# The expert queries projected with tokens as the output rows, and turned afterwards

## What was changed

A query panel was computed by feature: four output blocks, each of eight matmuls with a 128x128 block of the weights held and the 128 tokens of hT moving. It is now computed by token: eight matmuls with a block of hT held and 512 columns of the weights moving. ScalarE copies the result to a new buffer PQT, TensorE transposes its four blocks, and ScalarE copies those to PQ, where the scores read them as before. ScalarE's copy of the panel comes two beats earlier in its schedule than its copy did, and its copy of the turned keys one beat earlier. The panel loses the two beats of background that stood in its middle.

```diff
     for j in range(PAIRS):
-        out += [("keys", j), ("score_q", j)]
+        out += [("keys", j), ("qt", j), ("score_q", j)]
...
-        b |= {("query", j): at, ("query_take", j): at + 5, ("score_q", j): at + 6, ("score_take", j): at + 7}
+        b |= {("query", j): at, ("query_take", j): at + 3, ("query_turn", j): at + 4, ("score_q", j): at + 6, ("score_take", j): at + 7}
...
+        PQT = [cut(7168 + PANEL * i, PANEL) for i in range(2)]
...
                 for j in range(PAIRS):
-                    panel((T, "query", j), B["query", j], True)
+                    panel((T, "query", j), B["query", j], False)
                     if j == 0:
                         pe.wait_ge(keys_in, due(keys_in, 16))
                     turn_to((T, "keys", j), [KEYS[:, 4 * j + i, :] for i in range(4)])
+                    at(B["query_turn", j])
+                    taken_pp(T, "query", j)
+                    turn_to((T, "qt", j), [PQT[j % 2][:, i * P:(i + 1) * P] for i in range(4)])
                     at(B["score_q", j])
-                    taken_pp(T, "query", j)
                     taken_tp(T, "keys", j)
+                    taken_tp(T, "qt", j)
...
-                    at(B["query", j] + 3)
+                    at(B["query", j] + 2)
                     to_features((T, "keys", j), KEYST[:, quads, :])
                     at(B["query_take", j])
                     ps, free = take(T, "query", j)
-                    act.activation(PQ[:, quads, :].rearrange("p c s -> p (c s)"), ps, ACT.Copy).then_inc(free, 1)
+                    act.activation(PQT[j % 2], ps, ACT.Copy).then_inc(free, 1)
+                    at(B["query_turn", j] + 1)
+                    to_features((T, "qt", j), PQ[:, quads, :])
```

## The program it belongs to

```python
def _peer_ffn(h, w_q, sub_keys, u, v):
    ht = h.reshape(T, D)
    qh = (ht @ w_q).reshape(T, PK_HEADS, 2, PK_DQ // 2)      # 1024 -> 2048 = 16 blocks of 128
    s = jnp.einsum('thcd,hcnd->thcn', qh, sub_keys, preferred_element_type=F32)
    s_a, i_a = lax.top_k(s[:, :, 0], PK_TOPK)
    s_b, i_b = lax.top_k(s[:, :, 1], PK_TOPK)
    ...
    top_s, sel = lax.top_k(cand_s, PK_TOPK)                  # 8 heads x 16 experts of each token
    gate = jax.nn.softmax(top_s, axis=-1).astype(h.dtype)
    ...
        act = jax.nn.gelu(jnp.einsum('td,thkd->thk', hb, u[ib]), approximate=False)
        return jnp.einsum('thk,thkd->td', gb * act, v[ib])
```

## The kernel as it stood

| | |
|---|---|
| time, median of 3 runs | 3535.53 us (3532.17 to 3535.86) |
| the profiled execution's own time, its span | 3529.78 us, 3527.9 us |
| busy: TensorE, VectorE, GpSimd, ScalarE | 77%, 68%, 58%, 20% of the span |
| mean granted TensorE clock | 0.899 |
| moved by DMA | 1353.23 MB, at a mean of 384 GB/s |

### Profiler output for the unedited kernel

One profiled execution on the slowest core, in us unless ns is written; L12 is line 12 of the kernel. 1 busy time (PEld: TensorE's weight loads), 2 busy tenths in 40 slices (PEclk: granted clock), 3 DMA queues, 4 the chain that ended last, 5 costly groups with the idle time before them and its releaser, 6 DMA issues.

```text
span 3527.9 us, 29457 instructions
## 1 busy us (share of the span) xinstructions
PE 2715.2 (77%) x9449; PEld 1480.0 (42%) x9449; DVE 2408.9 (68%) x5053; ACT 703.6 (20%) x1436; POOL 2044.6 (58%) x2062
## 2 busy tenths in 40 slices
PE   7668788678877887787876888877878687883668
PEld 5564344334533345443354433544435443441223
DVE  3489856886569765784557835577966688668764
ACT  2122212222112221111111111122221122210111
POOL 0055755657565674755547546464764747647776
PEclk9789989898998999899998899998989899997889
DMA  7299999999999999999999999999999999989999
GB/s 272 84 366 402 409 400 372 404 404 409 398 394 402 406 403 402 392 401 403 405 397 360 401 402 406 398 363 401 407 402 392 384 401 409 401 317 401 397 409 369
DMA packets 431095, 1353.23 MB, mean 384 GB/s; under 512 B 35376, under 2 KB 35616, under 8 KB 430944
## 3 DMA queue, kind: packets, MB, share of 16 engines
q0 software_dynamic: 295280, 1074.26, 77.6%
q1 hardware_dynamic: 129712, 262.22, 19.7%
q10 hardware_dynamic: 5952, 14.88, 1.3%
HBM read 1350.17 MB, written 1.05 MB: 383 GB/s over the span
## 4 chain that ended last, share of the span: by engine, by line
DMA 39%; PE 26%; DVE 16%; POOL 12%; issue 6%; ACT 1%; DVEq 0%; SPq 0%; PEldq 0%; ACTq 0%; POOLq 0%
DMA ring<-in_pk_v,idx 24%; POOL ring L544 12%; PE VA L565 10%; PE PP L626 8%; DMA wring<-in_hg_w_in 7%; DVE ring L1137 5%; PE PP L632 4%; DMA ring<-in_pk_u,idx 4%; DMA wring<-in_rt_w_in 2%; PE PP L701 2%; DMA wring<-in_rt_w_out 1%; DMA wring<-in_pk_w_q 1%; PE PP L809 1%; DVE acc L1143 1%; DVE nidx L1408 1%
## 5 line engine op out<-in xcount | busy, mean ns | idle before, releaser
L565 PE MATMUL VA<-ring,diag 128*128 128x512 f32 x3072 | 1559.2, 650 | 483.4 <-DMA ring<-in_pk_v,idx 480.8
L1137 DVE CUSTOM_DVE_ANT_0 ring<-ring,HP 128x1024 f32<-128x1024 f32 x1024 | 1229.8, 1218 | 561.3 <-DMA ring<-in_pk_u,idx 547.0
L544 POOL DMA_INDIRECT ring<-in_pk_v,idx x1024 | 1026.9, 1003 | 886.2 <-PE VA L565 439.6
L544 POOL DMA_INDIRECT ring<-in_pk_u,idx x1024 | 1011.8, 988 | 581.2 <-issue 260.3
L565 PEld LDWEIGHTS VA<-ring,diag 128*128 128x128 f32 x3072 | 590.3, 204 | 1296.9 <-DMA ring<-in_pk_v,idx 668.3
L626 PE MATMUL PP<-hT,wring 128*128 128x128 f32 x3584 | 454.2, 291 | 102.0 <-DMA wring<-in_hg_w_in 55.7
L626 PEld LDWEIGHTS PP<-hT,wring 128*128 128x128 f32 x3584 | 449.3, 207 | 137.7 <-DMA wring<-in_hg_w_in 49.9
L876 ACT ACTIVATE diag<-ident,act_v 128x128 f32<-128x128 f32 x768 | 277.2, 394 | 933.1 <-PE VA L565 722.9
L1143 DVE SCALAR_TENSOR_TENSOR acc<-ring,act_v,acc 128x1024 f32<-128x1024 f32 x256 | 328.6, 1284 | 195.9 <-DMA ring<-in_pk_v,idx 188.7
L632 PE MATMUL PP<-wring,hT 128*128 128x512 f32 x800 | 374.2, 624 | 54.2 <-DMA wring<-in_hg_w_in 26.9
L632 PEld LDWEIGHTS PP<-wring,hT 128*128 128x128 f32 x800 | 159.4, 202 | 268.4 <-issue 194.7
(11 more groups left out here) (206 smaller groups left out, 1665.8 us busy)
## 6 DMA issues: line engine op xcount, KB each, us to landing
wring<-in_hg_w_in SPq DMA_DIRECT2D x32, 2048.0 KB, 19.7
wring<-in_pk_w_q SPq DMA_DIRECT2D x32, 2048.0 KB, 20.4
wring<-in_rt_w_in SPq DMA_DIRECT2D x24, 2048.0 KB, 20.4
wring<-in_at_w_in SPq DMA_DIRECT2D x18, 2048.0 KB, 20.4
wring<-in_hg_w_out SPq DMA_DIRECT2D x8, 2048.0 KB, 22.1
ring<-in_pk_u,idx POOLq DMA_INDIRECT x1024, 14.1
ring<-in_pk_v,idx POOLq DMA_INDIRECT x1024, 14.2
wring<-in_rt_w_out SPq DMA_DIRECT2D x8, 2048.0 KB, 20.3
```

Of the source, the lines that this page charges most:

```text
L544: pool.indirect_dma_start(ring[:, r, :], None, src, bass.IndirectOffsetOnAxis(ap=idx[:, turn % TILES, n:n + 1], axis=0), element_offset=tu ...
L565: last = pe.matmul(VA[:, c * PANEL:(c + 1) * PANEL], diag[:, (done - 1) % DIAGS, :], ring[:, beat % RING, c * PANEL:(c + 1) * PANEL], star ...
L1137: dve.tensor_tensor_reduce(ring[:, r, :], ring[:, r, :], HP[:, :], 1.0, 0.0, ALU.mult, ALU.add, act_v[:, t, n:n + 1]).then_inc(u_used, 1)
```

## On the chip

The kernel needs nearly the same time, 0.25% more.

| | before | after |
|---|---|---|
| time, median of 17 runs each | 3532.17 us (3529.25 to 3539.32) | 3542.2 us (3536.46 to 3547.65) |
| ratio after to before, 95% interval | | 1.0025 [1.0017, 1.0032] |
| span of the profiled execution | 3527.9 us | 3537.6 us |
| TensorE busy, weight loads busy | 2715.2 us, 1480.0 us | 2719.0 us, 1354.9 us |
| ScalarE busy | 703.6 us | 722.4 us |

The 17 runs of before include the three shown with its profile. The kernel became slower by 8.8 us; by the interval, by 6.0 to 11.3 us. TensorE is not less busy than before, although 91 us less was forecast. (The difference of 4 us means nothing: a second profile of the kernel before had 2707.3 us.)

What follows compares the result with a forecast made beforehand. The prediction took DMA, not TensorE, to bound most of the span where the change acts. It summed 6 to 7 us in turn 0 and about 15 us later to about 21 us saved: 3514 us, range 3492 to 3534.

Steps and rivals of the forecast that it cites:

- Step 1: Query panels: eight 512-column matmuls take 3.86 us against 7.31 us before, giving back 3.45 us a pair.
- Step 2: Each query pair: four added transposes, 0.60 us, and one more pass through ScalarE, at most 1.17 us.
- Step 3: Queries of turn 0, no background: about 1.7 us net gained a pair, 6 to 7 us for four.
- Step 4: Query stages of turns 1 to 7: earlier last score wins 1 to 4 us a turn, about 15 us.
- The rival that was named: Turns 1 to 7: extra ScalarE trip delays 28 pairs, a third exposed, +17 us, 3552 us; slower overall: 0.08.

## Afterwards

### Why the prediction was wrong

**The main cause.** For each pair of heads the change replaces 32 matmuls of 128 moving columns by 8 of 512. That is 4096 columns both times, so TensorE's work stays the same: such a panel took 7.31 us before and 7.03 us after, and TensorE was busy for 2715.2 us before (2707.3 us in a second profile) and 2719.0 us after. What is new is the turning: per pair four transposes, 0.66 us, and 0.73 us until ScalarE has copied them, 1.39 us in all, here called a trip. With the panel by token and the turning left out the kernel took 0.9998 [0.9988, 1.0007] of the time of before; with the turning, 1.0025 [1.0017, 1.0032]. The two intervals lie apart. The turning makes the kernel slower; the form of the panel does nothing that could be measured.

**Step 1, the cost of a panel by token: the step that failed.** The prediction read "32 of those took 15.43 us" from a timeline row of 512-column matmuls and made it 3.86 us for eight. The row's x32 counts records, and each of these float32 matmuls leaves two: the row is the mixer's two output panels, 16 matmuls. The same timeline shows it, as a query panel by feature is 32 matmuls in the program and x64 in its row (a transpose leaves one record: four stand as x4). Read rightly, two panels in 15.43 us are 7.7 us each (at a mean granted clock of 0.89 from 136 to 152 us), against 7.31 us: no gain to be had. The term was put at 3.45 us saved a pair; it measured 0.28 us. The forecast 91 us less of TensorE time did not come: 2719.0 us for 2715.2 us.

The trace of the kernel before also held a direct comparison, two panels of the first mixer in each form, by feature and then by token:

```profile
36.68 14.56 PE L626 MATMUL PP<-hT,wring 128*128 128x128 f32 x128 [0.78 <-DMA wring<-in_hg_w_in]
52.35 14.00 PE L632 MATMUL PP<-wring,hT 128*128 128x512 f32 x32 [1.11 <-DMA wring<-in_hg_w_in]
```

That is 7.28 and 7.00 us a panel.

The Trainium skill, page "TensorE: Matmul & The Clock Gate", section "Step-by-step: what each phase is for", says that a stream of matmuls takes in one moving column per cycle. The trace agrees within 4%, with 7.31 and 7.03 us for the same 4096 columns. The Trainium skill, page "FP8 and Floating Point Precision", section "TensorE Precision Notes", gives four passes for true float32. An estimate from these two pages of the Trainium skill is 4 x 4096 cycles at 2.4 GHz, 6.8 us, close to the measured 7.03 us.

**Step 2, the extra trip through TensorE and ScalarE.** It was priced at 0.60 us of transposes and at most 1.17 us of ScalarE; it measured 0.66 and 0.73 us. As a bound this was right.

**Step 3, turn 0, where nothing runs beside the queries, was to win 6 to 7 us: right that it is exposed, wrong in sign.** With 1.39 us paid and 0.28 us given back, a pair of turn 0 takes 11.0 us in place of 9.9 us. Four pairs that lose 1.11 us each lose 4.4 us, so the forecast's own sum for turn 0 comes out near the measurement once the panel and the trip go in with their measured times. Four pairs at 1.11 us lost are 4.4 us, so the forecast's own sum for turn 0 comes out right once the panel's term is mended. From the norm ahead of the queries to the first gates it took 48.1 us before and 52.8 us after, 4.6 us lost. Over three profiles each it was 48.1 to 49.0 us with the old form in turn 0, and 52.8 to 54.3 us with the new form there. That nothing hides there was shown by adding: four more trips for each pair of turn 0, 16 in all, moved the first gates by 33.4 us and the time from 1.0025 to 1.0128 [1.0112, 1.0143] of the time of before, about 36 us.

**Step 4, an earlier last score in turns 1 to 7: did not happen.** There was no TensorE time to win. From the first gates to the last update of x took 3320.6, 3324.3 and 3320.8 us in the three profiles with the old form in turns 1 to 7, and 3321.1, 3322.2 and 3322.3 us in three with the new form there: a mean of 3321.9 us both times. About 15 us less were forecast. VectorE's wait for the gates was to shrink and was 144.3 us before, 142.1 us after. The DMA rate behind the last score of turn 1 was 349 and 343 GB/s.

**The rival that was named** (a third of the trip's delay exposed in the 28 pairs of turns 1 to 7, +17 us) did not happen at that size with the one trip that the change adds: with the new form in turns 1 to 7 only, the kernel took at most 7.1 us more. But it was near. A second trip in each of these pairs cost 24.4 us in the profile, 0.87 us each. The later stages had room for most or all of one trip and not for two. Why this is so was not tested; the second trip also stood one beat nearer to the scores than the first.

**What stays open.** Turn 0 gives 4.6 us by the profiles, and the runs differ by 8.8 us (6.0 to 11.3). The rest, 1.4 to 6.7 us, is not placed. The times do not single out turn 0 either: with the new form in turn 0 only, the kernel took 1.0007 [0.9998, 1.0016] of the time of before, with the new form in turns 1 to 7 only 1.0011 [1.0002, 1.002], about 2.5 and 3.9 us. Two explanations of the rest are left. The first is a small cost in turns 1 to 7: 3.9 us would be 0.14 us for each of 28 trips, and the stretch from the first gates to the last update scatters by 3.7 us between two profiles of the kernel before, so it cannot be seen there.

The second is a later start. The norm came at 154.9 us in both profiles of the kernel before and at 157.5 to 160.0 us in the six of altered kernels, in a stretch whose work is the same in all eight. It has two parts. The recurrence's first matmuls, behind the first weight panels, began at 81.05 and 82.17 us in the kernel before and at 81.93 and 82.06 us in the two altered kernels without the turning in turns 1 to 7. They began at 83.56 to 85.88 us in the four with it, where DMA moved 248 to 257 GB/s in the first 80 us and not 263 to 267. From there to the norm it took 72.7 to 77.1 us in no such order, and the granted clock there differs even between two profiles of one program: between 100 and 120 us it was 0.55 in one profile of the kernel before and 0.83 in the other. A late norm can also be the profiled execution's own: with the new form in turn 0 only it came at 159.2 us in the slowest of eleven executions, 3538.83 us, where the median is 3533.99 us. There is one profile of each altered kernel, so whether the later start belongs to the programs was not shown.

### What to carry to other kernels

Count moving columns, not matmuls: a product by token and one by feature move the same number when both tiles are full, and then a turning afterwards is pure addition (here 7.31 and 7.03 us a panel, and 1.39 us for the turning). Before a duration per instruction is taken from a timeline row, check its count against the loops of the program, as one instruction can leave several records, and look for the new form elsewhere in the same trace. A step that costs little or nothing beside a saturated DMA is paid in full where the kernel has no background yet. A chain of short steps between two engines can cost more there than its parts, as 16 added trips did that took 33.4 us for an expected 22.2 us, at a lower granted clock.

### What the runs showed of the hardware

With four more trips a pair in turn 0, TensorE alternated between transposes of 0.66 us and idle stretches of 0.69 us, with none above 1.2 us in the stage, and its clock fell: the four transposes of a trip rose from 0.66 to 1.11 us, the scores behind them from 1.13 to 2.04 us, and the panel after that from 7.03 to 8.41 us. The granted clock of the stage was 0.78 (162 to 242 us), a mixture of the full level (2.4 GHz) and the half (1.2 GHz), where the changed kernel had 0.93 (162 to 210 us). So 16 trips cost 33.4 us, 2.09 us each, for the 1.39 us that a trip takes in the changed kernel. The Trainium skill, page "TensorE: Matmul & The Clock Gate", section "What's actually happening", says that the throttled clock (1.2 GHz) is the default and activity releases the full one (2.4 GHz); the trace agrees, as behind each panel of dense matmuls the transposes are back at 0.60 us.
